# A two-layer diffusion trunk on eight cores: weight slots in the order in which they come free, the first norm block by block, sums of squares inside the down tiles

## What was changed

- Slots are no longer written out. The program is built once to learn in which step each unit is freed; then `place_units` walks the units in order and gives each the slot that comes free first (the lowest slot number among equals). The first two wo units are held to slots 6 and 7, the other wo and the up units to slots 0 to 5. The order of the units changes in the early stage: bdx ahead of bda, DC ahead of DP, and zg 3 behind zf 1, DC, DP and DS.
- At the start all eight mod units are issued at once, then zg 0 and zg 1, then the rest as mod units are done; TensorE runs six mod units, then the sums of block 0, then the last two. The x blocks 1 and 2 are issued when mod units 4 and 6 are done. zg runs block by block with the sums of the next block behind each block, and ScalarE squares a block, evacuates the GELUs of the one before and takes the root, in this order.
- In FILL[0], zf 0 moves ahead of the convolution and zf 1 to the place behind it.
- In the down tiles, the sums of the tile before are emitted after the 11th of the 22 matmuls. The last sums of layer 0 move into zg of layer 1, behind its second group, and the root and the affines of block 2 behind the first two GELUs.
- The affines and multiplications of a finished block are done four after each of the next two tiles, for blocks 0 and 1.

```diff
@@ -36,19 +36,13 @@
     seq = []
     for l in range(DEPTH):
         if l == 0:
-            seq += [((0, "mod", u), (4, 5, 6, 7, 0, 1, 4, 5)[u]) for u in range(8)]
-        seq += [((l, "zg", 0), 2), ((l, "zg", 1), 3), ((l, "zx", 0), 0), ((l, "bda",), 6), ((l, "bdx",), 7), ((l, "zg", 2), 2),
-                ((l, "zf", 0), 4), ((l, "zx", 1), 1), ((l, "zf", 1), 5), ((l, "zg", 3), 3), ((l, "DP",), 4), ((l, "DC",), 5),
-                ((l, "DS",), 2), ((l, "zx", 2), 0), ((l, "zb", 0), 4), ((l, "za", 0), 5), ((l, "zx", 3), 1),
-                ((l, "zb", 1), 2), ((l, "za", 1), 3)]
-        cyc = (4, 0, 5, 2, 1, 3, 6, 7)
-        n = 0
-        for key in g_units(l):
-            seq.append((key, cyc[n % 8]))
-            n += 1
-        seq += [((l, "up", j), j % 6) for j in range(22)]
-        for p, slots in enumerate(((4, 5, 0), (1, 2, 3), (6, 7, 4), (5, 1, 0))):
-            seq += [((l, "dn", p, q), slots[q]) for q in range(3)]
+            seq += [(0, "mod", u) for u in range(8)]
+        seq += [(l, "zg", 0), (l, "zg", 1), (l, "zx", 0), (l, "zg", 2), (l, "zf", 0), (l, "bdx"), (l, "bda"), (l, "zx", 1),
+                (l, "zf", 1), (l, "DC"), (l, "DP"), (l, "DS"), (l, "zg", 3), (l, "zx", 2), (l, "zb", 0), (l, "za", 0), (l, "zx", 3),
+                (l, "zb", 1), (l, "za", 1)]
+        seq += g_units(l)
+        seq += [(l, "up", j) for j in range(22)]
+        seq += [(l, "dn", p, q) for p in range(4) for q in range(3)]
     return seq
 
 
@@ -91,7 +85,25 @@
 
 
 UNITS = _units()
-UIDX = {key: i for i, (key, _) in enumerate(UNITS)}
+UIDX = {key: i for i, key in enumerate(UNITS)}
+
+
+def place_units(tab):
+
+    free = {s: (-1, None) for s in range(8)}
+    for key in UNITS:
+        l, kind = key[0], key[1]
+        slots = range(8)
+        if kind == "wo" and key[2] < 2:
+            slots = (6, 7)
+        if kind == "up" or (kind == "wo" and key[2] >= 2):
+            slots = range(6)
+        if key == (l, "up", 0):
+            free[6] = free[7] = (tab.freed[(l, "R1")], (l, "R1"))
+        s = min(slots, key=lambda i: (free[i][0], i))
+        tab.slot[key] = s
+        tab.before[key] = free[s][1]
+        free[s] = (tab.freed[key], key)
 
 
 def _unit_len(key):
@@ -214,7 +228,7 @@
 
 
 FILL = [
-    ([("zg", 4)], [("zf", 0)], [("zf", 1)], []),
+    ([("zg", 4), ("zf", 0)], [("zf", 1)], [], []),
     ([("zg", 5)], [("zf", 2)], [("zf", 3)], []),
     ([("zg", 6)], [("f1", 0), ("f1", 1)], [("f2", 0)], [("f2", 1)]),
     ([("zg", 7)], [("f1", 2), ("f1", 3)], [("f2", 2)], [("f2", 3)]),
@@ -421,8 +435,8 @@
                 return psr.of(key)
 
             def weights(key):
-                slot = UNITS[UIDX[key]][1]
-                n = len([1 for k2, s2 in UNITS[:UIDX[key] + 1] if s2 == slot])
+                slot = tab.slot.get(key, 0)
+                n = len([1 for k2 in UNITS[:UIDX[key] + 1] if tab.slot.get(k2, 0) == slot])
                 w.wait_ge(ws_full[slot], 16 * n)
                 return WS[:, slot, :]
 
@@ -593,22 +607,25 @@
 
             w.wait_ge(dve_done, at(("consts",)))
             step("start")
-            for m in range(8):
-                sums("n1", 0, 0, m, m == 0, m == 7)
             banks(0, 5)
             for u in range(8):
                 step("mod", u)
                 mod_unit(0, u)
+                if u == 5:
+                    for m in range(8):
+                        sums("n1", 0, 0, m, m == 0, m == 7)
             for l in range(DEPTH):
 
                 banks(0, 5)
                 step("zg", l)
                 for b in range(3):
+                    for i in range(4):
+                        z(("zg", l, i, b), weights((l, "zg", i // 2)), i % 2, b, "n1")
+                        if l and (b, i) == (0, 1):
+                            sums("n1", 1, 2, 7, False, True)
                     if l == 0 and b < 2:
                         for m in range(8):
                             sums("n1", 0, b + 1, m, m == 0, m == 7)
-                    for i in range(4):
-                        z(("zg", l, i, b), weights((l, "zg", i // 2)), i % 2, b, "n1")
                 through((l, "zg", 0))
                 through((l, "zg", 1))
                 banks(0, 8)
@@ -706,15 +723,18 @@
                     us = [weights((l, "dn", p, q)) for q in range(3)]
                     w.wait_ge(dve_done, at(("fact", l, 21, b)))
                     ps = bank(("dn", l, m, b))
-                    group(("dn", l, m, b), ps[:, :], [(us[k // 8][:, 256 * (k % 8) + 128 * (m % 2):256 * (k % 8) + 128 * (m % 2) + 128],
-                                                       ffact[:, k, BLK[b]]) for k in range(22)])
+                    for k in range(22):
+                        if k == 11 and n:
+                            sm, sb_ = DN[n - 1][1:]
+                            sums(nx[0], nx[1], sb_, sm, sm == 0, sm == 7)
+                        ins = h.matmul(ps[:, :], lhsT=us[k // 8][:, 256 * (k % 8) + 128 * (m % 2):256 * (k % 8) + 128 * (m % 2) + 128],
+                                       rhs=ffact[:, k, BLK[b]], start=(k == 0), stop=(k == 21))
+                    ins.then_inc(pe_done, tick("pe", ("dn", l, m, b)))
                     if n % 6 == 5:
                         for q in range(3):
                             through((l, "dn", p, q))
-                    if n:
-                        sm, sb_ = DN[n - 1][1:]
-                        sums(nx[0], nx[1], sb_, sm, sm == 0, sm == 7)
-                sums(nx[0], nx[1], 2, 7, False, True)
+                if l:
+                    sums("nf", 1, 2, 7, False, True)
             step("end")
 
 
@@ -851,20 +871,23 @@
             for m in range(8):
                 square("n1", 0, 0, m)
             root("n1", 0, 0)
-            for m in range(8):
-                square("n1", 0, 1, m)
             for b in range(3):
                 for m in range(8):
                     affine("n1", 0, b, m)
                 if b < 2:
+                    for m in range(8):
+                        square("n1", 0, b + 1, m)
+                    for i in range(4):
+                        evac(("gelu", 0, i, b), ("zg", 0, i, b), act1[:, i, BLK[b]], same, AF.Gelu)
                     root("n1", 0, b + 1)
-                if b == 0:
-                    for m in range(8):
-                        square("n1", 0, 2, m)
             for l in range(DEPTH):
-                for b in range(3):
+                for b in range(3) if l else (2,):
                     for i in range(4):
                         evac(("gelu", l, i, b), ("zg", l, i, b), act1[:, i, BLK[b]], same, AF.Gelu)
+                        if l and (b, i) == (0, 1):
+                            root("n1", 1, 2)
+                            for m in range(8):
+                                affine("n1", 1, 2, m)
                 if l:
                     w.wait_ge(x_out, stores(("n1", 1)))
                 for c in range(8):
@@ -934,11 +957,11 @@
                 nx = ("n1", 1) if l == 0 else ("nf", 1)
                 for n, (p, m, b) in enumerate(DN):
                     square(nx[0], nx[1], b, m)
-                    if p == 3 and m == 7:
+                    if p == 3 and m == 7 and (l or b < 2):
                         root(nx[0], nx[1], b)
-                        if l == 0:
-                            for mm in range(8):
-                                affine("n1", 1, b, mm)
+                    if l == 0 and p == 3 and b:
+                        for mm in range(4 * (m - 6), 4 * (m - 6) + 4):
+                            affine("n1", 1, b - 1, mm)
 
 
         def dve_program(h):
@@ -1226,8 +1249,8 @@
                             tgr.of(("ga", l, j, b)), ALU.add, ALU.mult, [psr.k(("ff", l, j, b, 1)), tgr.k(("ga", l, j, b))])
                 nx = ("n1", 1) if l == 0 else ("nf", 1)
 
-                def normed(b):
-                    for m in range(8):
+                def normed(b, ms):
+                    for m in ms:
                         if l == 0:
                             scaled("n1", 1, b, m)
                         else:
@@ -1239,36 +1262,28 @@
                     w.wait_ge(pe_done, at(("dn", l, m, b)))
                     stt(("x", nx[0], nx[1], b, m), XS[:, m, BLK[b]], psr.of(("dn", l, m, b))[:, :], modT[:, l, cond(b), 40 + m:41 + m],
                         XS[:, m, BLK[b]], ALU.mult, ALU.add, [psr.k(("dn", l, m, b))])
-                    if p == 3 and m == 6 and b:
-                        normed(b - 1)
-                normed(2)
+                    if p == 3 and b:
+                        normed(b - 1, range(4 * (m - 6), 4 * (m - 6) + 4))
+                normed(2, range(8))
 
 
         def pool_program(h):
             w = Seen(h)
             state = {"next": 0}
 
-            def occupant(n):
-
-                key, slot = UNITS[n]
-                if key[1] == "dn" and key[2:] in ((2, 0), (2, 1)):
-                    return (key[0], "R1")
-                old = [k2 for k2, s2 in UNITS[:n] if s2 == slot]
```

(29 more changed lines are left out.)

## The program it belongs to

```python
h = rmsnorm(x, norm1_g) * (1 + sc1) + sh1                 # sh, sc, g come from silu(cond) @ w_mod
zx, zg, zf, zc, zs, zgate = split(h @ w_in)
xc = dwconv1d(zx, 4 taps)
y_a = (gelu(zg) * (rglru_fwd(xc) + rglru_bwd(xc))) @ lru_out       # block-diagonal gates, linear scans
y_b = fft2(zf).real @ fourier_out
y_c = silu(layernorm(dwconv1d(za * sigmoid(zb), 31 taps))) @ conf_out
y_d = (bs * dwconv1d(cs * xs, 3 taps)) @ sc_out
x = x + g1 * (sum_b(sigmoid(zgate_b + b_gate) * y_b) @ w_o)
h2 = rmsnorm(x, norm2_g) * (1 + sc2) + sh2
a, v = split(dwconv(h2 @ ffn_up))                          # 3x3 for latents, 3 taps for context
x = x + g2 * ((gelu(a) * v) @ ffn_down)
```

## Where the time went without the edit

| | |
|---|---|
| median of 3 runs | 2543.3 us |
| lowest of these | 2541.79 us |
| profiled execution, its own time | 2547.18 us |
| its span, slowest core (core 7) | 2545.7 us |
| spans of the 8 cores | 2514.2 to 2545.7 us |
| granted TensorE clock, mean by core | 0.924 to 0.940 of full |

### One profiled run, no edit

The page is one execution under the profiler, slowest core; times in us unless marked ns, Lnnn a source line. Parts: engine busy times, 40 slices in busy tenths (PEclk is TensorE's granted clock), DMA queues, the critical chain, the costliest instruction groups (busy, mean ns, idle before and its releaser), DMA issues.

```text
span 2545.7 us, 36063 instructions; the slowest of 8 cores (2514.2 to 2545.7 us)
## 1 busy us (share of the span) xinstructions
PE 2176.2 (85%) x12896; PEld 961.9 (38%) x12896; DVE 1018.0 (40%) x1339; ACT 940.5 (37%) x1354; POOL 515.4 (20%) x463
## 2 busy tenths in 40 slices
PE   1677778889968879999898877789999989999797
PEld 0233323434433334444343332334444433444343
DVE  1237684125323533233113486732545442233213
ACT  1557572245212432222115675623622252222111
POOL 1125664011010111111001255730000101111000
PEclk8787889989989989999898988899999999999898
DMA  8353444555654489999723335344362159999922
GB/s 158 72 112 76 83 101 78 126 101 115 167 103 96 124 185 233 236 231 229 216 81 83 91 75 108 77 85 106 68 162 50 46 152 229 226 233 231 257 48 100
DMA packets 117245, 340.60 MB, mean 134 GB/s; under 512 B 21072, under 2 KB 21328, under 8 KB 117072
## 3 DMA queue, kind: packets, MB, share of 16 engines
q1 hardware_dynamic: 84384, 220.76, 33.1%
q0 software_dynamic: 32688, 117.52, 26.1%
HBM read 267.45 MB, written 25.20 MB: 115 GB/s over the span
## 4 chain that ended last, share of the span: by engine, by line
PE 66%; DMA 9%; SPq 6%; DVE 6%; ACT 4%; issue 4%; POOL 4%; DVEq 0%; ACTq 0%; POOLq 0%
PE ps L440 57%; SPq L1427 5%; PE ps L696 5%; DMA XS<-PD 3%; DMA WS<-wpack 3%; DMA XS<-xin 3%; PE ps L486 2%; DVE R L1041 2%; POOL XS L1290 1%; SPq L1392 1%; DVE R L948 1%; PE ps L472 1%; ACT XS L728 1%; POOL R L1303 1%; DVE XS L958 1%
## 5 line engine op out<-in xcount | busy, mean ns | idle before, releaser
L440 PE MATMUL ps<-hT,WS 128*128 128x512 bf16 x5568 | 1284.2, 387 | 66.5 <-DMA WS<-wpack 20.6
L440 PEld LDWEIGHTS ps<-hT,WS 128*128 128x128 bf16 x5568 | 548.2, 100 | 767.2 <-issue 151.8
L440 PE MATMUL ps<-R,WS 128*128 128x512 bf16 x2208 | 523.0, 384 | 35.2 <-DMA WS<-wpack 33.5
L1270 POOL DMA_DIRECT2D WS<-wpack x226 | 124.2, 565 | 1522.3 <-PE ps L440 498.5
L440 PEld LDWEIGHTS ps<-R,WS 128*128 128x128 bf16 x2208 | 215.6, 99 | 299.3 <-issue 50.9
L728 ACT ACTIVATE TG<-ps,dpl 128x512 f32<-128x512 f32 x192 | 132.1, 688 | 436.5 <-PE ps L440 436.4
L962 DVE CAST PD<-ps 128x512 bf16<-128x512 f32 x180 | 117.4, 688 | 439.8 <-DMA XS<-PD 156.6
L726 ACT ACTIVATE PD<-ps 128x512 bf16<-128x512 f32 x156 | 85.1, 601 | 445.4 <-DMA XS<-PD 184.3
L958 DVE SCALAR_TENSOR_TENSOR TG<-TG,ps 128x512 f32<-128x512 f32 x144 | 99.0, 687 | 281.5 <-ACT TG L728 221.3
L696 PE MATMUL ps<-XS,DG 96*32 96x512 bf16 x2156 | 156.8, 409 | 40.5 <-DMA XS<-PD 27.7
L728 ACT ACTIVATE TG<-ps,ppt 128x512 f32<-128x512 f32 x156 | 105.6, 690 | 113.4 <-PE ps L696 95.1
(11 more groups left out here) (107 smaller groups left out, 1690.8 us busy)
## 6 DMA issues: line engine op xcount, KB each, us to landing
WS<-wpack POOLq DMA_DIRECT2D x218, 512.0 KB, 10.0
XS<-PD SPq DMA_DIRECT2D x462, 212.8 KB, 7.9
XS<-PD SPq DMA_DIRECT2D x256, 96.4 KB, 2.3
XS<-xD SPq DMA_DIRECT2D x24, 768.0 KB, 9.5
WS<-PD SPq DMA_DIRECT2D x66, 212.8 KB, 8.6
xD<-XS SPq DMA_DIRECT2D x6, 2048.0 KB, 8.9
XS<-XS SPq DMA_DIRECT2D x96, 101.5 KB, 2.2
XS<-PD SPq DMA_DIRECT2D x96, 96.2 KB, 5.5
```

The costliest lines, as they stand in the source:

```text
L440: ins = h.matmul(out, lhsT=a, rhs=b, start=(i == 0), stop=(i == n - 1))
L1270: h.dma_start(out=WS[:, slot, 0:_unit_len(key)], in_=wpack[n][:, 0:_unit_len(key)]).then_inc(ws_full[slot], 16)
```

## Forecast, written ahead of the run

TensorE bounds the kernel (85% of the span), so time lies in its waits. Gains of 97.9, less 37.4, plus 2.5, 6 and 7 make 76 us off 2547.2: 2471, by the median 2467 us; own range 2447 to 2487, outer 2437 to 2500.

## Measured

The edit saved 2.7% of the run time.

The changed kernel takes 2472.7 us (median) against 2542.6 of the kernel before beside it: ratio 0.9726, 95% interval 0.9704 to 0.9748, so 2.7% faster. 2467 was forecast, range 2437 to 2500. The profiled execution took 2472.41 us, the one before 2547.18.

What follows compares the result with a forecast made beforehand.

Steps and rivals of the forecast that it cites:

- Slots in the gate stage: Gate stage of layer 0: new slots remove five TensorE stalls for weight units and the slow matmuls after them, 58 us gained.
- zb 0 and up 0: Units zb 0 and, at the feed-forward start, up 0 are issued earlier in both layers: 24.3 and 14 us gained.
- The second rival: ScalarE or GpSimd set the pace at zb 0 and up 0, layer 0's end gains nothing: 2491 us, chance 0.17.
- The new lead 1 of zg 3: Channel step 2, both layers: zg 3, issued one step ahead of its use, stalls TensorE; 17.7 us lost each, 35.4 together.
- The first rival: The new stall at zg 3 doesn't come because GpSimd reaches that section early: 2432 us, chance 0.08.
- wo: Output projection units: layer 0 keeps its wait, 0 us; layer 1's wo 1 is issued late, about 2 us lost (0 to 6).
- The fill order: Channel 0: zf 0 fills TensorE's wait for shifted copies ahead of the first conv; 3 us gained per layer, 6 together.
- The start: From the first loads to the last zx evacuation of channel 0: 2.5 us gained (bounds -2.5 to +7).
- Down tiles: Sums inside tiles lose nothing; norms in halves shorten waits: 5.5 us gained at layer 0's end, 1.5 in layer 1's tail.
- The rule against it: Skill's rule that each ScalarE table switch also costs a drain, 2.66 us in total: 8 us less gain, 2475 us.

Runs made afterwards that it cites:

- the three added loads: Changed kernel with the old fill order of channel 0 plus three unit-sized loads on GpSimd's queue ahead of channel step 0 in each layer: 2492.1 us, ratio 0.9809.
- zg 3 early: Changed kernel with zg 3 directly behind zf 1 in the order of units, ahead of DC, DP and DS: 2440.6 us, ratio 0.9599.
- up late: Changed kernel with up 0 to 3 issued in a burst of their own, apart from wo's units: 2469.2 us, ratio 0.9703.
- the old fill order: Changed kernel with zf 0 back behind the convolution and zf 1 behind the forward recurrence in channel 0: 2476.4 us, ratio 0.9738.

## Afterwards

### Why the prediction was right, and where it was not

**Slots in the gate stage:** 58 forecast, 59.2 measured on core 7 (47 to 63 by core), and the old cycle put back costs 60.6. Reading lead per unit, with the price from the idle times and slow steps of the old trace, was sufficient.

**zb 0 and up 0:** 24.3 and 14 forecast, 24.6 and 15.6 measured. The second rival (cover fails) didn't come true. This is read from the trace; no run put these two waits back.

**The new lead 1 of zg 3:** its issue, its wait (16.2 us forecast, 16.23 and 13.46 measured) and its cause hold. The first rival is refuted.

**wo:** this step failed. "The first wo unit keeps lead 1 and its wait" booked nothing for layer 0, and layer 1 got 2 us with a bound of 6; on core 7, 4.4 and 7.3 were lost. The prediction took one landing time for every core, some 8 us for "a unit alone", though its row is the first of three units issued together; a unit that was issued by itself, in the run with other slots for wo, landed after 4.8 to 5.4 us. Before the change the first of wo's four units in layer 0 landed after 6.2 to 6.8 us on all cores. In the changed kernel the first of eight lands after 5.9 to 6.2 us on one core of each pair and after 9.8 to 10.7 on the other, and in layer 1 wo 1, the first of seven, after 6.6 to 6.8 and 10.2 to 10.5. On the early cores nothing is lost in layer 0, as forecast, and 2 to 4 us in layer 1; the rest is lost on the late ones, and core 7 is one of them in both layers. Why a core is late stays open (last section).

**The fill order:** the term itself was right (3 and 3 forecast, 3.9 and 2.3 measured). What the prediction left out is that the new slots also change how many units are in flight beside the first shifted copies. The 12.9 us that the order doesn't explain are the largest term that it doesn't have; the three added loads show the direction of it, and its size only roughly. It counted each load only for the step that reads it.

**The start:** the sign was wrong. Block 1's squares start at 72.5 us, not at 70: the block lands no earlier. The rest of that sum (17 us to the end of its affines, then zg, sums, root, affines, zg, zx) came out within 2 us. The forecast saw that zg of block 1 stands in this chain, but not that it need not.

**Down tiles:** 5.5 and 1.5 forecast, 6.0 and 2.5 measured on core 7, the latter within what cores differ by. The margin was 0.57 instead of 0.8 us, thin, but on the right side.

**The rule against it:** ScalarE's busy time rose by 7.7 us, six loads of 1.28; the next instruction starts 0.01 us behind the load in the row above, so the 8 us of drains that the rule asks for are not there.

### What to carry to other kernels

When loads share an ordered queue, list for every one the step in which its place is freed and the step that reads it; lead 1 is a stall. The trace gives its size if the landing is read from a load that was issued among as many others (zg 3 in layer 0: 16.2 us forecast and measured); read it on several cores, as it can differ between them (wo: 5.9 to 10.7 us). Then look at what else is in flight at the moment of each issue: a burst of loads is paid by copies of another queue. And test a chain at the start for work of an earlier block that stands in it without being needed by it.

### What the runs showed of the hardware that was not expected

Cores come in pairs (0 and 1, 2 and 3, ...) in which one waits longer. The landing of the first of the eight units at wo of layer 0 in the changed kernel, on core 7, then on core 6, which issues it 9.1 us earlier, each counted from its own first instruction:

```profile
DMA to landing us min/median/max: 10.7/10.7/10.7
```
```profile
DMA to landing us min/median/max: 5.9/5.9/5.9
```

In layer 1 it is 10.2 and 6.6 us. In that execution wo of layer 0 takes 27.7, 23.9, 27.2, 24.6, 28.0, 25.2, 24.5 and 29.6 us on cores 0 to 7: in each pair one is 2.6 to 5 us longer, and which one differs from profile to profile (core 7 here, core 6 in the run with zg 3 early). In the profiles of the changed kernel, zg 3 early, up late and the old fill order it is in every pair, in both layers, the core that issues later, 4 to 16 us behind the other. In the kernel before the two are 16 to 20 us apart in layer 0, the four loads of one have landed 15 us after its first issue, and no core lands late (6.2 to 6.8 us). That fits loads that meet the burst of the other core. The Trainium skill (HBM Reference, Specifications (TRN2)) says that the two cores of a domain share its bandwidth; these numbers agree with that. But the record doesn't tie the first instructions of two cores to one clock, and no run here loaded on one core of a pair alone, so the cause is not shown. With wo's units issued earlier the pairs' difference at wo is gone (16.56 us in layer 1, 23.8 to 24.5 in layer 0).
